# Turning the results of the 64-row experts: a product with two stacked identities, or plain transposes and a sum on VectorE

**Profiler page.** One profiled execution on the slowest core, in us unless ns is written; L12 is line 12 of the kernel. 1 busy time (PEld: TensorE's weight loads), 2 busy tenths in 40 slices (PEclk: granted clock), 3 DMA queues, 4 the chain that ended last, 5 costly groups with the idle time before them and its releaser, 6 DMA issues.

```text
span 1523.8 us, 18075 instructions
## 1 busy us (share of the span) xinstructions
PE 1417.7 (93%) x6909; PEld 1143.9 (75%) x6909; DVE 1183.6 (78%) x1055; ACT 992.2 (65%) x992; POOL 44.7 (3%) x53
## 2 busy tenths in 40 slices
PE   7998999999897889999999999999999999999984
PEld 7856888887794778777777777877777877777773
DVE  6565555565657678888998998898998898898895
ACT  5454543344536557777777777777777777777773
POOL 1130000000002010000000000000000000000000
PEclk9989999999999889999999999999999999999998
DMA  7604455545450736999999999999999999999991
GB/s 281 228 0 152 176 196 183 189 167 193 143 174 1 290 111 233 373 386 381 364 368 355 369 381 369 373 371 379 344 375 381 377 362 372 360 365 382 384 382 42
DMA packets 184041, 430.99 MB, mean 283 GB/s; under 512 B 6780, under 2 KB 9892, under 8 KB 183956
## 3 DMA queue, kind: packets, MB, share of 16 engines
q1 hardware_dynamic: 182996, 426.82, 76.7%
q0 software_dynamic: 960, 3.05, 0.7%
HBM read 428.53 MB, written 1.05 MB: 282 GB/s over the span
## 4 chain that ended last, share of the span: by engine, by line
PE 61%; DVE 23%; issue 8%; ACT 7%; DMA 0%; SPq 0%; DVEq 0%; ACTq 0%
PE bank L1728 17%; PE bank L1730 16%; PE bank L1729 16%; DVE w_lo L1047 15%; ACT w_hi L602 5%; PE bank L2111 2%; PE bank L2112 2%; PE bank L1869 1%; PE bank L2082 1%; PE bank L1834 1%; PE bank L2157 1%; PE bank L2091 1%; DVE arena L1614 1%; DVE at_hi L1607 1%; PE bank L1849 1%
## 5 line engine op out<-in xcount | busy, mean ns | idle before, releaser
L1047 DVE TENSOR_TENSOR w_lo<-raw,w_hi 128x2048 fp32r<-128x2048 f32 (+1 forms) x401 | 902.5, 2277 | 180.6 <-ACT w_hi L602 147.3
L602 ACT ACTIVATE w_hi<-raw 128x2048 fp32r<-128x2048 f32 (+1 forms) x366 | 692.9, 1907 | 183.0 <-PE bank L1730 139.0
L1728 PE MATMUL bank<-w_hi,act_hi 128*128 128x512 f32 (+1 forms) x792 | 309.9, 391 | 7.5 <-DVE act_lo L1163 4.1
L1730 PE MATMUL bank<-w_hi,act_lo 128*128 128x512 f32 (+1 forms) x792 | 306.7, 387 | 0.0
L1729 PE MATMUL bank<-w_lo,act_hi 128*128 128x512 f32 (+1 forms) x792 | 306.3, 387 | 0.0
L2111 PE MATMUL bank<-w_hi,act_hi 128*128 128x512 f32 x448 | 182.6, 408 | 22.5 <-DVE w_lo L1047 21.5
L1728 PEld LDWEIGHTS bank<-w_hi,act_hi 128*128 128x128 f32 x792 | 150.4, 190 | 39.3 <-DVE act_lo L1163 5.0
L2112 PE MATMUL bank<-w_lo,act_hi 128*128 128x512 f32 x448 | 175.6, 392 | 0.0
L1730 PEld LDWEIGHTS bank<-w_hi,act_lo 128*128 128x128 f32 x792 | 150.2, 190 | 30.7
L1729 PEld LDWEIGHTS bank<-w_lo,act_hi 128*128 128x128 f32 x792 | 150.4, 190 | 29.1
L1728 PE MATMUL bank<-w_hi,at_hi 128*128 128x512 f32 (+1 forms) x344 | 136.4, 397 | 9.3 <-DVE w_lo L1047 7.9
(11 more groups left out here) (244 smaller groups left out, 1447.3 us busy)
## 6 DMA issues: line engine op xcount, KB each, us to landing
raw<-in_moe_w_gate_dram SPq DMA_DIRECT2D x111, 1024.0 KB, 7.3
raw<-in_moe_w_up_dram SPq DMA_DIRECT2D x110, 1024.0 KB, 7.9
raw<-in_moe_w_down_dram SPq DMA_DIRECT2D x110, 1024.0 KB, 6.4
raw<-in_ffn_w_gate_dram SPq DMA_DIRECT2D x14, 1024.0 KB, 5.0
raw<-in_ffn_w_up_dram SPq DMA_DIRECT2D x14, 1024.0 KB, 5.1
raw<-in_ffn_w_down_dram SPq DMA_DIRECT2D x14, 1024.0 KB, 4.9
raw<-in_b_w_in_dram SPq DMA_DIRECT2D x10, 1024.0 KB, 5.1
raw<-in_a_w_out_dram SPq DMA_DIRECT2D x4, 1024.0 KB, 6.5
```

Of the source, the lines that this page charges most:

```text
L602: nc.scalar.activation(w_hi[:, ring, :, 0:width], src[:, :, 0:width], ACT.Copy).then_inc(cut_hi, 1)
L1047: nc.vector.tensor_tensor(w_lo[:, ring, :, 0:width], raw_at(c, turns)[0][:, :, 0:width], w_hi[:, ring, :, 0:width].bitcast(F32), ALU.subtr ...
L1728: nc.tensor.matmul(o, l_hi, r_hi, start=start, stop=False)
L1730: return nc.tensor.matmul(o, l_lo, r_hi, start=False, stop=stop)
```

**Old kernel.**

| | before |
|---|---|
| time, median of 3 runs | 1517.05 us (1516.64 to 1519.36) |
| profiled execution: its time, its span | 1525.84 us, 1523.8 us |
| TensorE (PE) busy | 1417.7 us, 93% |
| VectorE (DVE) busy | 1183.6 us, 78% |
| ScalarE (ACT) busy | 992.2 us, 65% |
| in the stretch 1000 to 1200 us: PE, DVE, ACT busy | 189.92, 177.46, 151.85 us |
| granted TensorE clock in that stretch | 1.00 |

**Task.**

```python
def swiglu(h, wg, wu, wd):
    return (jax.nn.silu(h @ wg) * (h @ wu)) @ wd

# moe_swiglu: D_MODEL = 1024, D_FF = 3584, N_EXPERTS = 8, TOP_K = 2, 256 tokens
logits = jnp.einsum('td,de->te', t, w_router)
top_v, top_e = lax.top_k(logits, TOP_K)
gate = jax.nn.softmax(top_v, axis=-1)
...
def expert_block(args):
    idx, e = args
    xb = t[idx]
    return swiglu(xb, w_gate[e], w_up[e], w_down[e])
```

**Patch.** The matrix `fold`, two 64x64 identities stacked, is gone. TensorE turns each of the four 128x128 blocks of a small gate or up result with a plain transpose, which fills the whole of bank 6. VectorE then adds column t and column t+64 of every block with a `reduce_sum` from PSUM to SBUF, once for the gate (after its cut of h+6) and once for the up result (ahead of the product). ScalarE's Silu reads the gate's sum from SBUF and waits for it. TensorE's turn of the up result waits until the gate has been added, instead of until the Silu is done.

```diff
--- before.py
+++ after.py
@@ -161,7 +161,6 @@
         one_col = sb("one_col", [P, 12])
         pickT = {k: sb(f"pickT_{k}", [P, TT, P], F32R) for k in "BS"}
         ye_lo1 = sb("ye_lo1", [P, FT, P], F32R)
-        fold = sb("fold", [P, SMALL])
         over_i = sb("over_i", [P, 1], I32)
         order_i = sb("order_i", [P, NE], I32)
 
@@ -218,6 +217,8 @@
         gate_s, up_s = small_parts[:, 0:FCH], small_parts[:, FCH:2 * FCH]
         sil_s = small_parts[:, 2 * FCH:2 * FCH + FT * SMALL].rearrange("p (f t) -> p f t", f=FT)
         hid_s = small_parts[:, 3 * FCH:3 * FCH + FT * SMALL].rearrange("p (f t) -> p f t", f=FT)
+        gate_sum, up_sum = (small_parts[:, at:at + FT * SMALL].rearrange("p (f t) -> p f t", f=FT)
+                            for at in (2 * FCH + FT * SMALL, 3 * FCH + FT * SMALL))
         junk_end = raw[:, 0, :, :].rearrange("p a n -> p (a n)").rearrange("p (t d) -> p t d", t=TT)
 
         xs = act_hi[:, :, P:2 * P]
@@ -293,7 +294,6 @@
         logits_sb = sem("logits_sb")
         logits_ps, gap, gap_exp, chosen_done = sem("logits_ps"), sem("gap"), sem("gap_exp"), sem("chosen_done")
         pos_ps, routed, ordered = sem("pos_ps"), sem("routed"), sem("ordered")
-        folded = sem("folded")
         picked = {k: sem(f"picked_{k}") for k in "BS"}
         gathered = {k: sem(f"gathered_{k}") for k in "BS"}
         x_hi_done = {k: sem(f"x_hi_done_{k}") for k in "BS"}
@@ -302,6 +302,7 @@
         pick_T = {k: sem(f"pick_T_{k}") for k in "BS"}
         gate_read, prod_done, prod_turned = sem("gate_read"), sem("prod_done"), sem("prod_turned")
         up_copied, gate_turned, up_turned = sem("up_copied"), sem("gate_turned"), sem("up_turned")
+        gate_added, up_added = sem("gate_added"), sem("up_added")
         sil_s_done, hid_s_done = sem("sil_s_done"), sem("hid_s_done")
         x2_hi_done, x2_done = sem("x2_hi_done"), sem("x2_done")
         ye_hi_done, ye_done = sem("ye_hi_done"), sem("ye_done")
@@ -1002,9 +1003,8 @@
                 if i:
                     cut(h + 6)
                 if kind == "S":
-                    act.wait_ge(gate_turned, n_small + 1)
-                    nc.scalar.activation(sil_s, bank[6][:, 0:FT * SMALL].rearrange("p (f t) -> p f t", f=FT),
-                                         ACT.Silu).then_inc(sil_s_done, 1)
+                    act.wait_ge(gate_added, n_small + 1)
+                    nc.scalar.activation(sil_s, gate_sum, ACT.Silu).then_inc(sil_s_done, 1)
                 if i:
                     cut(h + 7)
 
@@ -1342,7 +1342,6 @@
             nc.vector.memset(cell[:, 0:1], 1.0).then_inc(cell_set, 1)
             chained(nc.vector.memset(one_col[:, :], 0.0))
             dve.wait_ge(consts, 6)
-            nc.vector.tensor_tensor(fold[:, :], ident[:, 0:SMALL], ident[:, SMALL:P], ALU.add).then_inc(folded, 1)
             nc.vector.memset(one_col[:, B_HEADS:B_HEADS + 1], 1.0)
             dve.wait_ge(g_turned, 1)
             nc.vector.tensor_copy(g_col[:, :], bank[0][:, 0:40]).then_inc(g_turned, 1)
@@ -1589,12 +1588,24 @@
                 nc.vector.scalar_tensor_tensor(out=dst, in0=bank[b][:, :], scalar=gates_r[:, t, k:k + 1], in1=dst,
                                                op0=ALU.mult, op1=ALU.add).then_inc(y_acc, 1)
 
+            def add_parts(dst, done):
+
+                parts = bank[6][:, :].rearrange("p (f x t) -> p f t x", f=FT, x=2)
+                nc.vector.reduce_sum(dst, parts, AX).then_inc(done, 1)
+
+            def small_gate(r, i):
+
+                dve.wait_ge(gate_turned, N_SEQ // 2 * r + N_SMALL[i] + 1)
+                add_parts(gate_sum, gate_added)
+
             def small_product(r, i):
 
-                dve.wait_ge(up_turned, N_SEQ // 2 * r + N_SMALL[i] + 1)
-                dve.wait_ge(sil_s_done, N_SEQ // 2 * r + N_SMALL[i] + 1)
-                nc.vector.tensor_tensor(hid_s, bank[6][:, FT * SMALL:2 * FT * SMALL].rearrange("p (f t) -> p f t", f=FT),
-                                        sil_s, ALU.mult).then_inc(hid_s_done, 1)
+                n = N_SEQ // 2 * r + N_SMALL[i] + 1
+                dve.wait_ge(up_turned, n)
+                add_parts(up_sum, up_added)
+                dve.wait_ge(up_added, n)
+                dve.wait_ge(sil_s_done, n)
+                nc.vector.tensor_tensor(hid_s, up_sum, sil_s, ALU.mult).then_inc(hid_s_done, 1)
 
             def x2_lo(r, i):
 
@@ -1658,6 +1669,8 @@
                     big_product(r, i)
                 if i:
                     cut(h + 6)
+                if kind == "S":
+                    small_gate(r, i)
                 if o == 8 and q + 1 < PAIRS:
                     dve.wait_ge(pick_ps["B"], PAIRS * r + q + 1)
                     pick_rows("B", rank_of("B", q + 1), pos_r, chosen_r)
@@ -2150,19 +2163,17 @@
                     last = nc.tensor.transpose(bank[6][:, f * P:(f + 1) * P], hid_b[:, f * P:(f + 1) * P], ident[:, :])
                 last.then_inc(prod_turned, 1)
 
-            def turn_small(src, at, done):
-
+            def turn_small(src, done):
 
                 for f in range(FT):
-                    last = nc.tensor.matmul(bank[6][:, at + f * SMALL:at + (f + 1) * SMALL], src[:, f * P:(f + 1) * P],
-                                            fold[:, :], start=True, stop=True)
+                    last = nc.tensor.transpose(bank[6][:, f * P:(f + 1) * P], src[:, f * P:(f + 1) * P], ident[:, :])
                 last.then_inc(done, 1)
 
             def turn_up(r, i):
 
-                pe.wait_ge(sil_s_done, N_SEQ // 2 * r + N_SMALL[i] + 1)
+                pe.wait_ge(gate_added, N_SEQ // 2 * r + N_SMALL[i] + 1)
                 pe.wait_ge(up_copied, N_SEQ // 2 * r + N_SMALL[i] + 1)
-                turn_small(up_s, FT * SMALL, up_turned)
+                turn_small(up_s, up_turned)
 
             def between(r, i):
 
@@ -2237,7 +2248,7 @@
                     pe.wait_ge(x2_done, N_SEQ * r + i)
                 if kind == "S":
                     pe.wait_ge(gate_read, N_SEQ * r + i + 1)
-                    turn_small(gate_s, 0, gate_turned)
+                    turn_small(gate_s, gate_turned)
                 if i:
                     down_of(r, i - 1)
 
@@ -2261,7 +2272,6 @@
                             pe.wait_ge(y_acc, 4 * NE * (r + 1) - 3)
                         scatter("S", f, t, LAST_BANKS[t][f])
 
-            pe.wait_ge(folded, 1)
             experts(0)
             pe.wait_ge(routed, 1)
             over = pe.value_load(over_i[0:1, 0:1], min_val=0, max_val=T + SMALL)
```

**Effect.** Run time went up by 3.8%.

The changed kernel takes 1574.78 us (median of 4, 1572.45 to 1576.81) beside 1516.85 us of the kernel before (1514.05 to 1519.36): 57.9 us slower, ratio 1.0382, 95% interval 1.0358 to 1.0406. The forecast was 1576 us.

The account below looks back on a forecast made before the run. It took no single engine as the bound, the path going through VectorE's cuts with short waits for ScalarE's. Per S chunk 2.2 - 0.8 + 0.7 = 2.1 us, times 28 = 59 us slower: 1576 us, 80% range 1557 to 1592.

Parts of the forecast that it names:

- where the gate's sum stands: VectorE's gate sum after its cut of h+6: its place matters more than its 0.68 us, since ScalarE's Silu waits for it.
- The price of a sum: Each of VectorE's two sums per S chunk priced like the product reading 128x512 from PSUM, 0.68 us.
- The gate's delay: Late Silu and ScalarE's cut of h+7 behind it make VectorE's cut of h+7 start about 2.2 us later.
- What is given back: VectorE's next two cuts fill 4.58 of the 5.35 us until the small product, giving back 0.8 us.
- a path through VectorE's cuts that TensorE only follows: In each pair the path goes through VectorE's cuts, with short waits for ScalarE's; no single engine sets the pace.
- The up result: Second sum at the small product adds 0.7 us, with ScalarE's rounding and next cut in series behind it.
- The sum over 28 chunks: 2.2 - 0.8 + 0.7 = 2.1 us for each S chunk, times 28 = 59 us.
- TensorE's saving: Small turns shrink from 1.00 to about 0.60 us, 22 us over 56 turns; beside the path, none counted.
- The way to the other side: TensorE, 95% busy, sets the pace; sums and later Silu vanish in idle time: 1495 us; chance of faster 0.04.

**Why the prediction was right.**

**The main cause.** (Weight halves are numbered h, h+1 and so on in the order of their cuts; a pair is one B and one S position, 33.21 us before.) The kernel became 57.9 us slower (1516.85 to 1574.78 us) because the sums of the two halves were put on VectorE at two places where ScalarE and VectorE work one behind the other on the weight cuts. The larger part comes from the gate: ScalarE's Silu must now wait until VectorE has cut the next weight half and added the gate, and since each engine runs in program order, ScalarE's next weight cut stands behind that Silu. ScalarE waits 3.5 us for each gate, and VectorE then waits 2.29 us for the late cut, where it waited 0.76 us before. With only the gate changed the kernel took 37.3 us more than before, with only the up result 18.0 us more.

**Order, not work.** The forecast said that where the gate's sum stands matters more than its 0.68 us. This held. With the sum moved one weight cut earlier and nothing else changed, the kernel took 1533.83 us, 41 us less than the changed kernel, with the same instructions on every engine. And the kernel before, given only the wait of the Silu for VectorE's cut, without any sum, took 1538.84 us, 20.7 us more than without it.

**The price of a sum.** It was priced at 0.68 us, like a product of two operands that reads 128x512 float32 from PSUM, and measured 0.683 us in the mean. The Trainium skill, "VectorE: DVE Perf Modes", section "The perf-mode tier table", puts `tensor_reduce` and a `tensor_tensor` that reads PSUM in the same slowest tier; the trace agrees, 683 ns and 684 ns.

**The gate's delay.** Forecast: VectorE's cut of h+7 starts 2.2 us later. Measured in a pair in which no expert ends or begins, with only the gate changed: the sum takes 0.60 us of the engine's time before the idle time begins, and this is 2.29 instead of 0.76 us, together 2.13 us.

**What is given back.** This is the term that was too small for such a pair: VectorE's next two cuts were to take up 0.8 us of the delay, and they took up 1.03 us (2.13 us less the 1.10 us by which that pair grew). The forecast took two cuts at their printed 2.29 us each. The printed durations overlap: cuts that follow each other without idle time start every 2.20 us (three in 6.70 us, of which the last has its full 2.29 us). So late cuts catch up not only the two idle times of 0.43 us, 0.86 us, but 0.09 us more for each of the two. The Silu's wait put into the kernel before, without a sum, shows the same: a delay of 1.56 us, less 1.03 us, is 0.53 us, and 0.52 us was measured where 0.8 us was expected.

**Who set the pace before.** The forecast opened with a path through VectorE's cuts that TensorE only follows. In this part of a pair it was the other way round: before, ScalarE's cut of h+7 waited 1.58 us, and the next two 0.80 us each, for TensorE to be done with a slot, and that is why VectorE's cuts came 2.72 us apart with 0.43 us of idle time. The forecast did not need the reason, because it took the idle time from VectorE's timeline; but the reason says how much delay is free there: what TensorE's pace of 2.72 us leaves over VectorE's 2.20 us, twice, which is 1.03 us, and no more.

**The up result.** Forecast 0.7 us in series, measured 0.73 us in an ordinary pair with that part alone (33.21 to 33.94 us). There was no idle time there to take it up: the product, ScalarE's rounding of it and its next cut hang on the sum one behind the other, and the idle time of 1.63 us behind them stayed.

**The sum over 28 chunks.** Forecast 2.1 us each, 59 us. A step goes from one S chunk's small product to the next one's, 27 steps in all. The ordinary ones grew by 1.82 to 1.89 us, which alone would be 51 to 53 us. The others differ, and VectorE's timeline of the kernel before shows why: how much of the 2.2 us is given back depends on the idle time that follows. Two of its lines, from a pair in which a B expert ends and from the last S chunks, which follow one another without a B chunk:

```profile
990.09 2.29 DVE L1047 TENSOR_TENSOR w_lo<-raw,w_hi 128x2048 fp32r<-128x2048 f32 x1 [0.26 <-ACT w_hi L602]
1480.13 6.70 DVE L1047 TENSOR_TENSOR w_lo<-raw,w_hi 128x2048 fp32r<-128x2048 f32 x3 [0.71 <-ACT w_hi L602]
```

In the first, two more instructions of 0.68 us (the low parts of the expert's results) stand between the cuts and only 0.26 us is idle behind the late cut: 0.35 us was given back with only the gate changed, and the four such steps grew by 2.5 to 2.6 us in the changed kernel. In the second the three cuts already follow each other without idle time, nothing is given back, and the last two steps grew by 2.9 us each (17.06 to 19.97 us, and 8.64 to 11.54 us), which is the delay of 2.2 us and the 0.73 us of the up result in full. At the three steps in which an S expert's rows are gathered the growth was only 0.9 us. Two or three of the steps that follow a B expert's end grew by 2.3 to 2.7 us in the two traces of the changed kernel, and by 1.8 us in that of the changed kernel with every small turn on TensorE done twice; why is open. In one expert's cycle of seven (four ordinary steps, 2.6, 2.7 and 0.9 us) this came to 13.6 us, 1.94 us each. So the total came close to the forecast partly because an ordinary pair's overestimate of 0.2 to 0.3 us was made good by steps that the forecast had not looked at one by one; that part of the agreement is luck. On another chip the two kernels were 55.0 us apart, not 57.9 us.

**TensorE's saving.** A turn did shrink from 1.00 to 0.60 us, and 56 turns would be 22 us. The forecast counted none of it. For the changed kernel this held nearly everywhere: with every small turn done twice, 0.44 us more each, it took 1572.85 us beside 1571.53 us on the same chip, and the experts' stretch was 927.1 beside 927.7 us, where 24 us more would have shown if TensorE had been last at these points. It did not hold at the three steps with a gather, where TensorE's work on the gathered rows stands right behind its turn of the up result and the sum falls into VectorE's idle time (3.12 us before). With only the up result changed these three steps became 0.45 to 0.50 us shorter, while an ordinary pair became 0.73 us longer: there the shorter turn counted, 1.4 us in all. The Trainium skill, "Perfetto Trace Analysis", section "Transposes", advises a transpose rather than a standard matmul for a logical transpose. Here the transposes are indeed cheaper on TensorE; the kernel lost because the addition, which the product did on the way, had to go to another engine.

**The way to the other side.** The rival was that TensorE, 95% busy in this stretch before, sets the pace, and that the later Silu and the sums vanish in idle time, for 1495 us. It took an engine that is busy nearly all the time for one that is last everywhere. TensorE did set the pace in part of each pair, as said above, and there the delay found idle time to run into, but only 1.03 us of it beside the 2.13 us of the gate's delay. The rest came out behind: TensorE's waits for VectorE's cuts at the large products went from 7.0 to 41.3 us between 700 and 1500 us, and its share of the chain that ended last from 61% to 38%.

**What to carry to other kernels.**

When work moves from one engine to another, look first at what stands in program order behind the instruction that must now wait, and follow that to the next hand-over; here a sum of 0.68 us behind one weight cut cost 37 us in 28 uses, and one cut earlier nothing that showed. Price an added wait as the delay of the next instruction of the waiting engine, less the idle time that follows on the path, look for the places where that idle time is missing, and take the spacing of instructions back to back rather than their printed durations. Time taken off an engine that is 95% busy is worth nothing at points where it then waits for another engine's result: of 56 shorter turns, three showed.

**What the runs showed that was not expected.**

The same `reduce_sum` over the same bank costs nothing that can be seen between two weight cuts in VectorE's busiest stretch, and 0.73 us ahead of the small product: with the gate's sum moved one cut earlier and the up result's sum in place, an ordinary pair took 33.94 us, just what it took with the up result's sum alone. It filled idle time: what VectorE waited ahead of its cut of h+7 went from 0.76 to 0.20 us.

The same change cost four different amounts in 25 of the 27 steps, 0.9, 1.8, 2.5 and 2.9 us, with the same added instructions in each: only the idle time behind them differed, and at the smallest the shorter turn.

ScalarE's Silu of 128x256 values is slower from SBUF than from PSUM: 0.42 us in the changed kernel, 0.38 us before.
